# Third-group scores of a pair in 32-column tiles at once, and the first pair's second-group keys added up while x comes in

## The chip, the cores and the metric

The kernel runs on the 8 cores of one Trainium2 chip, one program on each core. The time is device microseconds of the slowest core, from the first to the last instruction and what lies around them. Three runs of the kernel before took 640.09, 640.31 and 640.45 us; the median is 640.31 us.

## The reference

Two layers over 1024 tokens of 1024 channels, in float32: an attention layer and a convolution layer. Only the attention layer is touched here. Each of 16 heads (64 channels) is attended three times, with queries and keys of three groups of projections; group g looks back over a window with a stride:

```python
WIN_DIL = ((128, 1), (512, 4), (2048, 16))
...
q = _apply_rope(qkv[:, :, 0], cos, sin)
k = _apply_rope(qkv[:, :, 1], cos, sin)
v = qkv[:, :, 2]
for g, (window, dilation) in enumerate(WIN_DIL):
    o_g, lse_g = _dilated_window_attention(q[:, :, g], k[:, :, g], v[:, :, g],
                                           dilation, window // dilation)
...
wts = jax.nn.softmax(jnp.stack(lses, axis=0), axis=0)
o = jnp.sum(wts[..., None] * jnp.stack(outs, axis=0), axis=0)
```

A query of the third group therefore needs only the keys of its own residue modulo 16, one of the second group those of its residue modulo 4.

## The kernel before, in words

Each core computes 128 tokens of its own with 32 ahead of them (160 queries) and all the keys that they need. Tokens are laid out by residue modulo 4 (`RES = 4` residues of `NL = 256` tokens, 40 queries in each). Heads go in 8 pairs (`HPAIRS`); one 128-row tile holds both heads of a pair. All engines (TensorE `PE`, its weight loads `PEld`, VectorE `DVE`, ScalarE `ACT`, GpSimd `POOL`, SyncE `SP` with its DMA queue) run an order written out by hand, and semaphores join them.

For each pair, `project(hp, c)` computes 11 chunks of projections (`CHUNK_LIST`), each a sum over 8 steps k of the 1024 channels. Key and value chunks use three float32r products for each k (`three_passes`: high x high, high x low, low x high; `IN_PARTS` says which tables of keys and queries are held so). The DVE multiplies keys and queries by the rotary tables (`turn`, `rotate_queries`), the POOL adds the halves (`rotate`). `scores(hp, s)` then computes for residue s the scores of both heads' 40 queries (80 rows, `NROW`): 288 columns of group 0 in three passes, 168 columns of group 1 in one float32 product, and all 256 keys of the residue for group 2 in three passes, although 3 of 4 are masked. `mask_and_max`, `exps` and `normalise` do the softmax over 712 columns on the DVE and ACT; `transpose(hp, s)` turns the result in 6 float32 transposes (4 of groups 0 and 1, L529, and 2 of group 2, L532), ACT copies them (`prob_copy`), and `times_v` multiplies by the values in column halves of the array (L548, L554). `transpose_v` (L505) turns the values. The two halves of a pair's attention lie between the projections of the next pair.

The prologue, `first_keys`, adds up the first two chunks of pair 0 as the eight tiles x[k] come in from memory. ACT makes each tile's high part (`h_hi`) and its square, DVE the low part (`low_part`, L1049) between the steps of the rotary angles; `sum_squares` (L577) adds the squares in four 32-row tiles of the output. The root of that sum scales the tables, and `spread` (L589) lays the tables out for all residues before DVE can turn the first keys. `turn_rstd` (L598 to L605) is a run of one-column products once, in pair 0. After the eighth pair come the mixing of the third group's values, the output product and the second layer.

## Time and profile before

| What | Value |
|---|---|
| median of three runs | 640.31 us (640.09 to 640.45) |
| the profiled execution | 639.39 us, span of its slowest core (core 3) 637.6 us |
| spans of the eight cores | 635.6 to 637.6 us |
| mean granted TensorE clock of the cores | 0.958 to 0.962 |
| pair loop, whole | about 41 to 437 us of the span |

Times in rows are us from the span's start. A matmul in float32 stands as two records in the trace (x8 is four products), one in float32r as one. Records of the PE overlap, since the next product starts while the last drains: the cost of a group of products is read from the end of what stood before it to its own end, not from its duration.

### The profile page before, as it was taken

The page shows a single profiled execution, that of the slowest core. Times are in us where ns is not written, and L with a number is a line of the kernel's source. Part 1 is how long each engine was busy: PE and PEld are TensorE (multiplying, and loading weights), DVE is VectorE, ACT ScalarE, POOL GpSimd, SP SyncE. Part 2 cuts the span into 40 slices and gives each one's busy share as a digit, 9 for nine tenths or more (in the row PEclk, how much of TensorE's full clock was granted, in tenths as well). Part 3 has the DMA queues.
Part 4 walks back from the last instruction along what each step waited for, and adds up shares of the span by engine and source line. Part 5 has one row for each costly group of instructions (what it writes and reads, how often), then busy time and mean ns, then how long its engine had stood idle before and what let it go on. Part 6 is the DMA issues. An engine that isn't in the chain of part 4 may idle for free. (4 is left out here: it accounts for less than half of the span.)

```text
span 637.6 us, 12292 instructions; the slowest of 8 cores (635.6 to 637.6 us)
## 1 busy us (share of the span) xinstructions
PE 618.7 (97%) x4688; PEld 581.5 (91%) x4688; DVE 391.8 (61%) x928; ACT 272.4 (43%) x683; POOL 243.3 (38%) x245
## 2 busy tenths in 40 slices
PE   6999999999999999999999999999999899999988
PEld 5589899999999999999999999998889898999988
DVE  4766297397387388388388488454550526994332
ACT  5743216307307307306306406257540534885431
POOL 3458255365365365365356256000000102992010
PEclk8999799999999999999999999999999998888878
DMA  8936013313313313313413413264779683767541
GB/s 236 317 121 195 6 61 103 101 59 104 105 54 102 111 54 98 115 47 98 121 44 99 125 43 103 90 177 141 215 214 284 218 247 127 210 198 230 169 133 34
DMA packets 24778, 84.65 MB, mean 133 GB/s; under 512 B 3056, under 2 KB 4752, under 8 KB 24592
## 3 DMA queue, kind: packets, MB, share of 16 engines
q1 hardware_dynamic: 24384, 83.73, 43.0%
q8 instruction: 38, 0.62, 0.4%
q10 hardware_dynamic: 336, 0.13, 0.2%
q14 instruction: 20, 0.16, 0.1%
HBM read 83.33 MB, written 0.52 MB: 132 GB/s over the span
## 5 line engine op out<-in xcount | busy, mean ns | idle before, releaser
L145 PE MATMUL all_bank_p<-layer_h_hi,all_w_hi 128*128 128x336 f32 (+2 forms) x480 | 166.6, 347 | 4.3 <-DVE layer_h_lo L1049 4.2
L146 PE MATMUL all_bank_p<-layer_h_lo,all_w_hi 128*128 128x336 f32 (+2 forms) x480 | 160.5, 334 | 0.0
L147 PE MATMUL all_bank_p<-layer_h_hi,all_w_lo 128*128 128x336 f32 (+2 forms) x480 | 160.2, 334 | 0.0
L193 POOL TENSOR_TENSOR all_w_lo<-all_w_raw,all_w_hi 128x1024 fp32r<-128x1024 f32 x39 | 93.3, 2392 | 116.0 <-ACT all_w_hi L187 116.0
L145 PEld LDWEIGHTS all_bank_p<-layer_h_hi,all_w_hi 128*128 128x128 f32 x480 | 91.1, 190 | 13.4 <-issue 6.9
L147 PEld LDWEIGHTS all_bank_p<-layer_h_hi,all_w_lo 128*128 128x128 f32 x480 | 91.1, 190 | 6.1
L146 PEld LDWEIGHTS all_bank_p<-layer_h_lo,all_w_hi 128*128 128x128 f32 x480 | 91.2, 190 | 5.0
L772 ACT ACTIVATE at_x_or_values_and_prob<-at_x_or_values_and_prob,at_bias 80x712 f32<-80x712 f32 x32 | 28.5, 892 | 144.0 <-DVE at_bias L1007 144.0
L956 DVE TENSOR_TENSOR at_rope_parts_or_mixed<-all_bank_p,all_sin 64x160 f32<-64x160 f32 (+3 forms) x120 | 69.5, 579 | 1.6
L953 DVE TENSOR_TENSOR at_rope_parts_or_mixed<-all_bank_p,all_cos 128x512 f32<-128x512 f32 (+2 forms) x37 | 27.4, 740 | 45.0 <-PE all_bank_p L147 39.8
L494 PE MATMUL all_bank_p<-all_h_queries,all_w_raw 128*128 128x160 f32 x368 | 54.5, 301 | 0.0
L898 POOL TENSOR_TENSOR at_keys_hi<-at_rope_parts_or_mixed 128x512 fp32r<-128x512 f32 (+1 forms) x24 | 26.9, 1120 | 64.9 <-DVE at_rope_parts_or_mixed L956 64.9
L494 PEld LDWEIGHTS all_bank_p<-all_h_queries,all_w_raw 128*128 128x128 f32 x368 | 50.7, 190 | 0.4 <-issue 0.4
L1559 POOL TENSOR_TENSOR ta_acc<-ta_acc,ta_tap 128x128 f32<-128x128 f32 x85 | 35.4, 455 | 37.5 <-ACT ta_tap L1465 37.5
L784 ACT ACTIVATE at_x_or_values_and_prob<-all_bank_t,at_rstd_of_keys 128x80 f32<-128x80 f32 (+1 forms) x128 | 30.8, 322 | 32.8 <-PE all_bank_t L532 32.3
L187 ACT ACTIVATE all_w_hi<-all_w_raw 128x1024 fp32r<-128x1024 f32 x40 | 42.1, 1054 | 3.4 <-PE all_bank_t L147 2.6
L1002 DVE TENSOR_TENSOR at_x_or_values_and_prob<-all_bank_s,layer_mask 80x288 f32<-80x288 f32 x32 | 14.5, 454 | 46.7 <-PE all_bank_s L147 46.3
L1548 POOL MEMSET ta_warm<- 128x1 f32 x1 | 0.1, 98 | 97.4 <-POOLq L429 97.4
L1652 DVE SCALAR_TENSOR_TENSOR all_bank_o<-ta_u,all_chan,all_bank_o 128x128 f32<-128x128 f32 x131 | 35.8, 348 | 0.0
L792 ACT ACTIVATE at_deep_prob<-all_bank_t,at_rstd_of_keys 64x20 f32<-64x20 f32 x128 | 34.8, 272 | 1.2
L1014 DVE TENSOR_SCALAR at_x_or_values_and_prob<-at_x_or_values_and_prob,at_den 80x712 f32<-80x712 f32 x32 | 31.9, 997 | 1.1
L1465 ACT ACTIVATE ta_tap<-ta_u,all_chan 128x128 f32<-128x128 f32 x85 | 30.0, 395 | 0.5 <-POOL ta_acc L1559 0.2
(250 smaller groups left out, 1195.2 us busy)
## 6 DMA issues: line engine op xcount, KB each, us to landing
all_w_raw<-w SPq DMA_DIRECT2D x136, 512.0 KB, 4.9
all_w_raw<-xt SPq DMA_DIRECT2D x8, 512.0 KB, 4.5
at_x_or_values_and_prob<-xk SPq DMA_DIRECT2D x5, 512.0 KB, 9.6
ta_pp_weights<-pw SPq DMA_DIRECT2D x1, 1024.0 KB, 9.1
all_h_queries<-xq SPq DMA_DIRECT2D x1, 640.0 KB, 10.0
all_cos<-xk SPq DMA_DIRECT2D x1, 512.0 KB, 13.0
all_sin<-xk SPq DMA_DIRECT2D x1, 512.0 KB, 14.2
at_deep_prob<-xk SPq DMA_DIRECT2D x1, 512.0 KB, 15.5
```

What stands on the lines that cost most here:

```text
L145: pe.matmul(out, lhs[0], rhs[0], start=first, stop=False)
L146: pe.matmul(out, lhs[0], rhs[1], start=False, stop=False)
L147: return pe.matmul(out, lhs[1], rhs[0], start=False, stop=last)
L187: act.activation(self.hi[n % NW][:], self.raw[SPLIT[n] % NRAW][:], ACT.Copy).then_inc(self.s_hi, 1)
L193: eng.tensor_tensor(self.lo[n % NW][:], self.raw[SPLIT[n] % NRAW][:], f(self.hi[n % NW][:]), ALU.subtract).then_inc(self.s_lo, 1)
L494: last = pe.matmul(out[:, 0:NQ], w.whole(i, k), keep.hq[:, k, :], start=k == 0, stop=k == KC - 1)
L784: act.activation(probT[0:rows, s % 2, i * NROW:(i + 1) * NROW], bank_t[0:rows, at + i * NROW:at + (i + 1) * NROW], ACT.Copy, scale=rcol[0: ...
L792: last = act.activation(to, source, ACT.Copy, scale=rcol[rows, r:r + 1])
L956: last = dve.tensor_tensor(by_sub_residue(sin_part[there, 0:n], c), by_age(src[here, 0:n], c), sin[here], ALU.mult)
L1014: dve.tensor_scalar(prob[s][:], prob[s][:], den[s][:], None, ALU.mult).then_inc(s_norm, 1)
L1559: pool.tensor_tensor(sums[n % 2][:], sums[n % 2][:], tap[g % len(tap)][:], ALU.add).then_inc(s_padd, 1)
L1652: dve.scalar_tensor_tensor(dst, src, wk, dst, ALU.mult, ALU.add).then_inc(s_dtap, 1)
```

## The change

The third group's scores leave `scores`. A new `third_scores(hp)` runs once in a pair, ahead of `scores(hp, 0)`: for each residue s and each sub-residue j of 4, one float32 product of 32 query rows (20 of them filled, both heads) with the 64 keys of that residue modulo 16, into rows 32j to 32j+32 of the output. Keys and queries of group 2 are no longer held in parts. All query tables, scores, masks and probabilities now have their rows by sub-residue in 32-row places (128 rows, the rest zero), so `scores` loads 128 columns of weights where it loaded 80, and a row of probabilities has 520 columns, not 712. `transpose` turns 116 rows with a permutation (`order`) that puts them back in order: 4 transposes as before and 1 of the third group, where there were 2, each with 116 moving columns. DVE adds the third group's mask once in a pair (`mask_third`), and POOL adds group 2's keys in 1 operation, not 3.

The order of chunks changes, so that the queries' chunks follow all keys of groups 2 and 1; `transpose(hp-1, 0)` and `(hp-1, 1)` each stand one chunk earlier. In the prologue, the weights K1 are loaded ahead of x[2]; constants and positions follow x[2] on SP's queue and no longer go out on ACT's; squares have three buffers, the third being the slot of the weights V1, which with the masks behind it is loaded once six squares are summed. `second_group(k)` adds up pair 0's chunks 2 and 3: k = 0, 1, 2 between the steps of the first chunks, k = 3 to 7 behind them.

```diff
-CHUNK_LIST = [("2a", 2, K2), ("2b", 2, K2), ("Q", 2, Q2), ("1a", 1, K1), ("1b", 1, K1), ("Q", 1, Q1), ("0", 0, K0), ("Q", 0, Q0),
+CHUNK_LIST = [("2a", 2, K2), ("2b", 2, K2), ("1a", 1, K1), ("1b", 1, K1), ("Q", 2, Q2), ("Q", 1, Q1), ("0", 0, K0), ("Q", 0, Q0),
...
-        IN_PARTS = (0, 2)
+        IN_PARTS = (0,)
...
                 for k in range(KC):
-                    if k == KC - 2:
+                    if k == 2:
                         w.load(sp, K1)
                     sp.dma_start(x[k], a.xk[k * P:(k + 1) * P, :]).then_inc(s_x[k], 16)
+                    if k == 2:
+                        sp.dma_start(keep.consts[:], a.consts).then_inc(s_consts, 16)
+                        for r in range(RES):
+                            sp.dma_start(pos_i[32 * r:32 * r + 32, :], a.pos[r, :].partition_broadcast(32)).then_inc(s_pos, 16)
...
+                def third_scores(hp):
+                    pe.wait_ge(s_rot, NKC * (hp + 1))
+                    pe.wait_ge(s_rotq, NG * (hp + 1))
+                    pe.wait_ge(s_qpad, NQPAD)
+                    wait(pe, s_mask3, hp)
+
+                    for s in range(RES):
+                        for j in range(SUB):
+                            rows = slice(j * PLACE, (j + 1) * PLACE)
+                            at = s * NL + j * DEEP
+                            last = pe.matmul(bank_s[rows, HALF + s * DEEP:HALF + (s + 1) * DEEP], queries[2][:, s, rows], keys[2][:, at:at + DEEP],
+                                             start=True, stop=True)
+                    last.then_inc(s_sc3, 1)
...
-                    for t in range(NPAIR):
-                        i = NTILE + t
-                        last = pe.transpose(bank_t[:, at + i * NROW:at + (i + 1) * NROW], prob[s][:, KX2 + t * P:KX2 + (t + 1) * P], square)
+                    last = pe.transpose(bank_t[:, at + NTILE * NROW:at + NTILE * NROW + SROW], prob_twice[s][0:SROW, :], square)
...
+                        if k % 2 == 1 and k < KC - 1:
+                            second_group(k // 2)
+                    for k in range(KC - 2, KC):
+                        sum_squares(k)
+                    for k in range(KC // 2 - 1, KC):
+                        second_group(k)
...
                 low_part(0)
+                low_part(1)
+                low_part(2)
                 dve.wait_ge(s_pos, 16 * RES)
```

The PE, at the first pair's first scores, before (bank_s holds scores; `at_keys_hi` and `_lo` are parts of keys):

```order
L147 MATMUL all_bank_o<-layer_h_hi,all_w_lo 128x336
L145 MATMUL all_bank_s<-at_keys_hi,at_queries_hi 80x288
L146 MATMUL all_bank_s<-at_keys_lo,at_queries_hi 80x288
L147 MATMUL all_bank_s<-at_keys_hi,at_queries_lo 80x288
L519 MATMUL all_bank_s<-at_keys,at_queries 80x168
L145 MATMUL all_bank_s<-at_keys_hi,at_queries_hi 80x256
L146 MATMUL all_bank_s<-at_keys_lo,at_queries_hi 80x256
L147 MATMUL all_bank_s<-at_keys_hi,at_queries_lo 80x256
L505 MATMUL all_bank_t<-all_ident,at_v_turned_in 128x128 x2
```

The same place of the changed kernel:

```order
L150 MATMUL all_bank_o<-layer_h_hi,all_w_lo 128x336
L554 MATMUL all_bank_s<-at_keys,at_queries 32x64 x16
L148 MATMUL all_bank_s<-at_keys_hi,at_queries_hi 128x288
L149 MATMUL all_bank_s<-at_keys_lo,at_queries_hi 128x288
L150 MATMUL all_bank_s<-at_keys_hi,at_queries_lo 128x288
L541 MATMUL all_bank_s<-at_keys,at_queries 128x168
L530 MATMUL all_bank_t<-all_ident,at_v_turned_in 128x128 x2
```

The three passes of 256 columns are gone from each of a pair's four scores, and 16 products of 32 rows by 64 columns stand once ahead of the first.

The DVE in the prologue of the changed kernel (`layer_h_lo` is the low part of x[k]; L1135 to L1142 are the first steps of the angles):

```order
L1126 SCALAR_TENSOR_TENSOR layer_h_lo<-at_x_or_values_and_prob,all_chan,layer_h_hi 128x1024 x3
L1135 CAST at_rope_parts_or_mixed<-at_rope_parts_or_mixed 128x256
L1136 TENSOR_SCALAR at_rope_parts_or_mixed<-at_rope_parts_or_mixed,all_consts 128x256
L1138 TENSOR_SCALAR at_rope_parts_or_mixed<-at_rope_parts_or_mixed 128x256 x2
L1140 TENSOR_SCALAR at_rope_parts_or_mixed<-at_rope_parts_or_mixed 128x256 x2
L1142 TENSOR_SCALAR at_rope_parts_or_mixed<-at_rope_parts_or_mixed 128x256 x2
L1126 SCALAR_TENSOR_TENSOR layer_h_lo<-at_x_or_values_and_prob,all_chan,layer_h_hi 128x1024
```

Before, the low parts of x[1] and x[2] stood between these steps; now all eight operations of the angles stand between the low parts of x[2] and x[3].

## Rows read from the trace of the kernel before

**Rows 1.** The page, part 1: busy us of PE.

```profile
PE 618.7 (97%) x4688; PEld 581.5 (91%) x4688; DVE 391.8 (61%) x928; ACT 272.4 (43%) x683; POOL 243.3 (38%) x245
```

**Rows 2.** Stretches: us, busy of PE PEld DVE ACT POOL, clock, DMA.

```profile
200.00:250.00 50.00, 50.00 (x374) 47.30 (x374) 33.59 (x74) 18.27 (x51) 25.63 (x17) 1.00 0.31 97
72.00:74.00 2.00, 2.00 (x10) 1.70 (x11) 0.00 (x0) 0.00 (x0) 1.78 (x1) 0.50 0.00 0
```

**Rows 3.** Timeline of PE, one residue's scores: start us, us, instruction.

```profile
212.70 0.29 PE L147 MATMUL all_bank_s<-at_keys_hi,at_queries_lo 128*80 128x288 f32 x1
212.82 0.45 PE L519 MATMUL all_bank_s<-at_keys,at_queries 128*80 128x168 f32 x2
213.35 0.28 PE L147 MATMUL all_bank_s<-at_keys_hi,at_queries_lo 128*80 128x256 f32 x1
```

**Rows 4.** Timeline of PE, four 32-column tiles in the prologue, and what stands around.

```profile
17.85 0.40 PE L146 MATMUL all_bank_p<-layer_h_lo,all_w_hi 128*128 128x512 f32 x1
18.09 0.39 PE L147 MATMUL all_bank_p<-layer_h_hi,all_w_lo 128*128 128x512 f32 x1
18.41 0.64 PE L577 MATMUL all_bank_o<-all_gated,all_ones 128*32 128x256 f32 x8
18.98 0.50 PE L145 MATMUL all_bank_p<-layer_h_hi,all_w_hi 128*128 128x512 f32 x1
```

**Rows 5.** Stretches of 10 ns, L577 alone: busy (records at work) of PE, PEld.

```profile
18.44:18.45 0.01, 0.01 (x4) 0.01 (x7) 1.00 0.00 0
18.66:18.67 0.01, 0.01 (x8) 0.00 (x0) 1.00 0.99 410
```

**Rows 6.** Timeline of PE, products with the values in column halves.

```profile
197.28 0.50 PE L548 MATMUL all_bank_o<-at_x_or_values_and_prob 128*64 128x80 f32 x8
197.61 0.61 PE L554 MATMUL all_bank_o<-at_x_or_values_and_prob 128*64 128x40 f32 x16
```

**Rows 7.** Timeline of PE, transposes of 80 and of 128 moving columns.

```profile
201.26 0.29 PE L147 MATMUL all_bank_p<-layer_h_hi,all_w_lo 128*128 128x288 f32 x1
201.39 0.44 PE L529 MATMUL all_bank_t<-all_ident,at_x_or_values_and_prob 80*128 80x80 f32 x4
201.67 0.30 PE L532 MATMUL all_bank_t<-all_ident,at_x_or_values_and_prob 80*128 80x80 f32 x2
...
218.28 0.28 PE L147 MATMUL all_bank_s<-at_keys_hi,at_queries_lo 128*80 128x256 f32 x1
218.40 0.60 PE L505 MATMUL all_bank_t<-all_ident,at_v_turned_in 128*128 128x128 f32 x4
```

**Rows 8.** Timeline of DVE and PE, pair 3: last reads ahead of the second transposes.

```profile
239.04 0.48 DVE L994 COPY at_x_or_values_and_prob<-all_bank_t 128x128 f32<-128x128 f32 x2
242.54 0.44 PE L529 MATMUL all_bank_t<-all_ident,at_x_or_values_and_prob 80*128 80x80 f32 x4
```

**Rows 9.** Timeline of PE in the prologue, its idle time in brackets.

```profile
27.90 0.48 PE L145 MATMUL all_bank_p<-layer_h_hi,all_w_hi 128*128 128x512 f32 x1 [0.18 <-DVE layer_h_lo L1049]
34.18 1.10 PE L589 MATMUL all_bank_t<-at_v_turned_in,at_x_or_values_and_prob 128*128 128x256 f32 x4 [1.27 <-DVE at_v_turned_in L1082]
```

**Rows 10.** Timeline in the prologue: x[4], x[5] arrive; issues; high part, angles, low part.

```profile
15.78 0.82 POOL L918 TENSOR_SCALAR all_h_queries<-at_x_or_values_and_prob,all_chan 128x160 f32<-128x160 f32 x1 [0.90 <-DMA at_x_or_values_and_prob<-xk]
17.51 0.92 POOL L918 TENSOR_SCALAR all_h_queries<-all_cos,all_chan 128x160 f32<-128x160 f32 x1 [0.92 <-DMA all_cos<-xk]
1.17 2.14 ACTq L804 DMA_DIRECT2D at_rope_parts_or_mixed<-pos  x4
16.19 1.14 ACT L815 ACTIVATE layer_h_hi<-at_x_or_values_and_prob,all_chan 128x1024 fp32r<-128x1024 f32 x1
13.46 0.73 DVE L1060 TENSOR_SCALAR at_rope_parts_or_mixed<-at_rope_parts_or_mixed 128x256 f32<-128x256 f32 x2
16.34 1.27 DVE L1049 SCALAR_TENSOR_TENSOR layer_h_lo<-at_x_or_values_and_prob,all_chan,layer_h_hi 128x1024 fp32r<-128x1024 f32 x1
```

**Rows 11.** Timeline of DVE, first mask of pair 0, behind the last rotation.

```profile
62.48 0.46 DVE L1002 TENSOR_TENSOR at_x_or_values_and_prob<-all_bank_s,layer_mask 80x288 f32<-80x288 f32 x1 [4.76 <-PE all_bank_s L147]
```

More of the change, by code:

```diff
@@ L558, in first_keys, with second_group @@
                 def first_keys():
+                    def second_group(k):
+                        if k == 0:
+                            pe.wait_ge(w.s_lo, 2)
+                        for c in (2, 3):
+                            last = three_passes(pe, like(bank_of(0, c)[:, 0:SIZES[c]], c), w.parts(1, k), [chosen(part[:, k, :], c) for part in h],
+                                                k == 0, k == KC - 1)
+                            if k == KC - 1:
+                                last.then_inc(w.s_mm, 1)
                     pe.wait_ge(w.s_lo, 1)
@@ L817, in _ @@
                         i = k - LAG
-                        wait(act, s_sum, i - 1)
-                        act.activation(squares[i % 2], x[i], ACT.Square).then_inc(s_sq, 1)
+                        wait(act, s_sum, i - 2)
+                        act.activation(squares[i % 3], x[i], ACT.Square).then_inc(s_sq, 1)
                 act.wait_ge(s_consts, 16)
@@ L906, in _ @@
                 pool.memset(keep.ones[:], 1.0).then_inc(s_const, 1)
+                for table in (*map(f, (part[:] for part in queries[0])), queries[1][:], queries[2][:]):
+                    pool.memset(by_place(table)[:, :, FILLED:], 0.0).then_inc(s_qpad, 1)
                 pool.memset(keep.ident[:], 0.0).then_inc(s_ident, 1)
@@ L975, in rotate_queries @@
                         for e in range(2):
-                            at, mine = slice(e * NQL, (e + 1) * NQL), keep.consts[:, 5 + e:6 + e]
-                            last = dve.scalar_tensor_tensor(queries[g][1][:, :, at], like(q_straight, c), mine, f(queries[g][0][:, :, at]),
-                                                            ALU.mult, ALU.subtract)
+                            at, mine = slice(e * NQD, (e + 1) * NQD), keep.consts[:, 5 + e:6 + e]
+                            high, low = (by_place(part[:])[:, :, at] for part in queries[g])
+                            last = dve.scalar_tensor_tensor(low, q_sum, mine, f(high), ALU.mult, ALU.subtract)
                     last.then_inc(s_rotq, 1)
@@ L1729, in score_mask @@
     own = RES * np.arange(NL)
-    tq = own[ATQ:]
-    by_sub = np.arange(NL).reshape(DEEP, SUB).T.reshape(-1)
+    by_sub = own.reshape(DEEP, SUB).T
     def mask(tk, shift, dilation, reach):
-        d = tq[:, None] - tk[None, :] + shift
-        ok = (d >= 0) & (d <= reach) & (d % dilation == 0) & (tk + start >= 0)[None, :]
-        return np.tile(np.where(ok, np.float32(0), np.float32(NEG)), (2, 1))
-    return (np.concatenate([mask(own[AT0:], shift, 1, 128) for shift in range(RES - 1, -RES, -1)], axis=1),
-            np.concatenate([mask(own[AT1:], 0, 4, 512), mask(own[by_sub], 0, 16, 2048)], axis=1))
+        rows = np.zeros((SUB, PLACE, tk.shape[-1]), np.float32)
+        for j in range(SUB):
+            keys = tk[j] if len(tk) == SUB else tk[0]
+            d = own[ATQ + j::SUB][:, None] - keys[None, :] + shift
+            ok = (d >= 0) & (d <= reach) & (d % dilation == 0) & (keys + start >= 0)[None, :]
+            rows[j, 0:FILLED] = np.tile(np.where(ok, np.float32(0), np.float32(NEG)), (2, 1))
+        return rows.reshape(SUB * PLACE, -1)
+    return (np.concatenate([mask(own[None, AT0:], shift, 1, 128) for shift in range(RES - 1, -RES, -1)], axis=1),
+            np.concatenate([mask(own[None, AT1:], 0, 4, 512), mask(by_sub, 0, 16, 2048)], axis=1))
 def constants(core):
```

146 lines of the change are left out of this document (90 added, 56 removed).

## The prediction

> **What bounds the kernel now.** I read the page first: the PE is busy 618.7 us of a span of 637.6, the other engines 61% and less [rows 1]. Then stretches. In the pair loop the PE is busy 50.00 of 50 us at the full clock, and DVE, ACT and POOL have from a third to two thirds of the time free [rows 2]. So in that loop nothing that DVE, ACT or POOL save shortens anything, and every product's time counts. Only then the PE's timeline, for what one group of products costs. There the duration in a row misleads, because records overlap; I take ends (start plus duration) and subtract the end of what stood before.
>
> **Third group, removed.** In one residue's scores the group-1 product ends at 212.82 + 0.45 = 213.27, the last third-group pass at 213.35 + 0.28 = 213.63 [rows 3]: 0.36 us. Four in a pair, eight pairs: 32 x 0.36 = 11.5 us taken from the PE, 1.44 a pair.
>
> **Third group, added.** Sixteen products of 64 columns in 32-column tiles, 32 records, are not in this trace; I build their price. A float32 record streams 168 columns in half of 0.28 us (from 212.70 + 0.29 = 212.99, the end of the pass ahead, to 213.27) [rows 3], so 0.83 ns a column and 0.053 us for 64. Do four tiles run together? The sum of squares has exactly such tiles, with 256 columns: four records are at work within 18.44 and eight at 18.66, each four in different tiles [rows 5], and the group of 8 records runs from 18.48 (end of the product ahead) to 19.05 [rows 4]. One after another they would stream 8 x 0.213 = 1.7 us. So tiles overlap; the next plain product ends at 19.48, 0.43 after, where such products otherwise follow every 0.24 (17.85, 18.09) [rows 4]. All told the burst costs 19.48 - 18.48 - 0.24 = 0.76 us for two rounds of 0.213, so about 0.34 us go into entering and leaving the tiles. The change makes four residues of two records, eight rounds. What a change of weights costs a round shows in the products with the values: L548 ends at 197.78, L554 at 198.22, 16 records in two tiles, eight rounds, 0.055 us each where the stream of 40 columns is 0.033 [rows 6]. That is 0.022 a round. I take 8 x (0.053 + 0.022) + 0.34 = 0.94 us a pair, 7.5 us in all. Bounds: below, no cost for the change of weights, 0.77 a pair; above, each record as dear as one of L554 (0.44 / 16 = 0.0275), 32 x 0.0275 + 0.34 = 1.22; farthest, no overlap at all, 32 x 0.053 + 0.34 = 2.05. I lie nearer the lower end, since L577 is the row with the same tile width, and there the second round's weights were loaded ahead.
>
> **Transposes.** A residue has 5 instead of 6, but each moves 116 columns, not 80. Six of 80 end at 201.97, the product ahead at 201.55: 0.42, 0.070 each. Four of 128 end at 219.00, the one ahead at 218.56: 0.44, 0.110 each [rows 7], also where only 72 columns are stationary. A line between them gives 0.100 at 116. So 5 x 0.100 - 0.42 = +0.08, and 32 times that is +2.6 us. This step costs, although it takes a transpose away. Bounds: 5 x 0.070, if the stationary side set the price, is 32 x -0.07 = -2.2 us; 5 x 0.110 is +4.2 us. The two groups have the same stationary width for the most part and differ in the moving one, which speaks for the line.
>
> **Scores of groups 0 and 1** load 128 columns of weights for 80. A projection product with 128 columns and 288 moving is followed by the next after 0.13 us, a score product with 80 after 0.12 [rows 3, 7]: 0.
>
> **The other engines.** DVE gets one more mask a pair but masks, reduces and normalises 520 columns for 712; POOL loses four operations of 512 columns a pair, ACT's exponent shrinks. All of it lies beside a PE that is never idle here: 0. The reordering moves the second transposes of a pair ahead by a chunk of queries, 16 records of 160 columns at 0.83 ns, 2.1 us. They wait for DVE's last read of turned values: it ended at 239.52, the transposes started at 242.54 [rows 8], so 3.0 us of slack, of which 2.1 go: 0, and 0.9 us remains, more since DVE's work ahead of it shrinks. If DVE were later by more, each pair would wait by the excess. Q2's chunk stands later, and its weight slot and K1's behind it in SP's queue come free later by two chunks; the DMA share is 0.31 in the loop [rows 2], 0. `third_scores` waits for the rotations that `scores(hp, 0)` behind it waited for at the same place, and for a mask of a pair ago: 0.
>
> **The prologue.** The PE's list is the same, only moved, so it can gain only idle time: 0.18 us and 1.27 us, the latter for the scaled tables [rows 9]; the five `second_group` steps behind the sums of squares, 30 products of 336 columns, 0.24 x 336/512 = 0.16 us each, 4.7 us, now cover that. It can lose in two places. K1's 512 KB ahead of x[2] shifts x[2] to x[5] by one slot, 17.51 - 15.78 = 1.7 us [rows 10]. The five small DMAs cost SP about 0.5 us of issue each (2.14 for four) ahead of x[3] [rows 10], issued then by about 7 us, long before its data can come (15.8). x[2] takes the slot of x[3], near 14.1, since x[4] came at 15.78; ACT's high part and DVE's low part of it (1.14 and 1.27 us) end near 16.6. The PE, with `second_group(0)` behind its steps 0 and 1, wants it at about 17.2: no wait. But then DVE has eight angle operations of some 0.35 us ahead of the low part of x[3] [rows 10], which so ends near 20.5. The PE began step 3 at 18.98 [rows 4]; it now has one burst of squares less ahead of it (0.76) and six products of 0.16 more, so it is there at 19.2 to 19.4: a new idle time of about 1.1 us. Later low parts, one in about 2 us, keep ahead of steps that now cost 2.2 us and 3.1 in turn. V1 and the masks, in SP's queue ahead of the next pair's weights, wait for six summed squares (about 31 us); the first mask stands at 62.48 [rows 11]: 0. The sums of squares end about 4 us later, and spreads and table reads come some 3 us later; a last wait of about 0.1 stands ahead of the chunk of group-0 keys, which shares a bank with them. Sum: -1.45 + 1.1 + 0.1, about -0.3 us. The late tables push DVE's rotations of pair 0 from an end at 62.48 - 4.76 = 57.7 [rows 11] to about 60.2; the PE, whose first score ended near 62.4 and is there a good us earlier, wants them at about 60.9. Just covered; cover gone, each us late is a us lost once. Bounds for the prologue: -1.5 (low part in time) to +2.
>
> **Sum.** -11.5 + 7.5 + 2.6 - 0.3 = -1.7 us. The profiled execution took 639.39 us, 1.8 more than its span, and 0.9 less than the median; a difference carries over, so 640.3 - 1.7 = 638.6 us.
>
> **Rivals.** Where a measurement tells from no change by about 0.2%, that is 1.3 us.
>
> First, *records pace like L554*: the new products cost 1.22 a pair. Then a pair is -1.44 + 1.22 + 0.32 = +0.10, in all +0.8 - 0.3 = +0.5: 640.8 us, within 0.2%. For it: L554 is the trace's only run of many short records in tiles. Against: its tiles load 64 columns, and four tiles here can hide one another's loads. The Trainium skill (TensorE: Matmul & The Clock Gate, section "Wait — 56ns, not 53.3ns?") has matmuls start no closer than about 25 ns however small they are; by it, an estimate, 32 x 25 ns + 0.34 is 1.14 us a pair, and the sum about 0. The trace speaks against that floor across tiles, for within 0.05 us of their start four products of L577 were at work.
>
> Second, slower: *the four tiles take turns*, as the weights must change 32 times and each tile waits for the one before. Then 2.05 a pair: (-1.44 + 2.05 + 0.32) x 8 - 0.3 = +7.1, 647.4 us. It decides from 1.12 + 0.04 us a pair for no gain, from about 1.3 for a loss over 0.2%. For it: in L554 two tiles together are hardly faster (0.055) than twice the stream of one (0.067). Against: L577's overlap.
>
> Third, *transposes don't lengthen*: -2.2 instead of +2.6, -6.5 in all: 633.8 us.
>
> Fourth, *the prologue waits*: DVE's rotations come later than the PE wants them, +2 instead of -0.3: 640.9 us. Then the second part of the change does not do what it says: the idle time at 34 us is filled and comes back as waits for low parts and rotations.
>
> The PE's clock stands at half behind `turn_rstd` (granted 0.50, so 1.2 of 2.4 GHz, at 72 to 74 us; ahead of it stand only the one-column products) [rows 2]; that run is unchanged, and when the clock falls there could differ by a us in either sign.
>
> **How the numbers follow.** Forecast 0.42, pace of L554 0.26, tiles in turn 0.10, transposes unchanged 0.10, prologue 0.12. Faster by over 0.2%: forecast and third, 0.52. Within: most of the first and two thirds of the fourth, 0.30. Slower: tiles in turn, and the rest of those two, 0.18. The range leaves out tiles in turn and half of the third: 635.5 to 642.0; the forecast's own is 637.2 to 639.0.
>
> **What would show it.** The 16 products of a pair: 0.94 us from the end ahead to the next plain product's, less one pitch; a residue's transposes 0.50 us; nothing of third-group passes; no idle PE at 34 us but about 1 us near 19 to 20; PE reaching pair 0's first scores 0.3 us earlier. Wrong, if the tiles' bursts come out over 1.1 us, if the PE waits for DVE or ACT in the loop, or if a pair's clock drops after the burst.

## The result and the profile after

The changed kernel takes 633.14 us (median of 9 runs, 631.9 to 634.58), the kernel before on the same chip 640.48 us: a ratio of 0.9886, 95% interval 0.9874 to 0.9898. So it is 7.3 us faster. The prediction was 638.6 us with a range from 635.5; the time lies below it. A second measurement of both, on another chip, gives 0.9897 (0.988 to 0.9914), 6.6 us. In some executions the cores of one half of the chip run at a lower clock and longer; times here and below are medians of all executions, while ratios and their intervals leave those out, and where the two differ the ratio counts. The profiled execution took 633.3 us; its slowest core is core 2, span 631.5 us. The sizes below are those of profiled executions.

The page, part 1, of the kernel after:

```profile
PE 614.2 (97%) x4816; PEld 575.1 (91%) x4816; DVE 379.7 (60%) x952; ACT 267.8 (42%) x683; POOL 202.9 (32%) x220
```

PE has 4.5 us less to do than before [rows 1] with 128 more matmul records; DVE loses 12 us, POOL 40, and in the pair loop PE never waited for either (in the prologue it did, see below). The stretches show the same picture as [rows 2] in the loop, and another one behind `turn_rstd`. Stretches of core 2 (us, busy of PE PEld DVE ACT POOL, clock, DMA share, GB/s):

```profile
200.00:250.00 50.00, 50.00 (x392) 47.08 (x391) 33.41 (x80) 19.38 (x58) 20.53 (x15) 1.00 0.33 92
70.00:72.00 2.00, 2.00 (x20) 1.86 (x20) 0.00 (x0) 0.05 (x1) 1.87 (x1) 0.89 0.04 8
72.00:74.00 2.00, 2.00 (x6) 1.54 (x5) 0.00 (x0) 0.00 (x0) 0.49 (x1) 0.50 0.00 0
74.00:76.00 2.00, 2.00 (x8) 1.56 (x8) 0.00 (x0) 0.00 (x0) 0.00 (x0) 0.76 0.00 0
```

PE is still busy without a gap in the loop, so there every microsecond is one of products. At 74 to 76 us the mean granted clock is 0.76, as it comes back within that stretch; before it was 0.50 there:

```profile
70.00:72.00 2.00, 2.00 (x22) 1.96 (x22) 0.18 (x1) 1.35 (x3) 0.57 (x1) 0.62 0.00 0
74.00:76.00 2.00, 2.00 (x6) 1.52 (x6) 0.00 (x0) 0.00 (x0) 0.00 (x0) 0.50 0.00 0
```

(those two rows are of core 3 of the kernel before). Cores differ in this: before, six cores stay at half clock until 75.6 to 77.3 us and two for half as long; after, it is four and four.

**The burst.** The timeline of PE, core 2, where the third group's scores stand, ahead of the first residue's others:

```profile
208.65 0.31 PE L149 MATMUL all_bank_p<-layer_h_lo,all_w_hi 128*128 128x336 f32 x1
208.81 0.32 PE L150 MATMUL all_bank_p<-layer_h_hi,all_w_lo 128*128 128x336 f32 x1
209.05 0.65 PE L554 MATMUL all_bank_s<-at_keys,at_queries 128*32 128x64 f32 x32
209.64 0.40 PE L148 MATMUL all_bank_s<-at_keys_hi,at_queries_hi 128*128 128x288 f32 x1
209.88 0.30 PE L149 MATMUL all_bank_s<-at_keys_lo,at_queries_hi 128*128 128x288 f32 x1
210.01 0.29 PE L150 MATMUL all_bank_s<-at_keys_hi,at_queries_lo 128*128 128x288 f32 x1
```

Read it as the prediction read L577 in [rows 4]: the product ahead ends at 209.13, the next plain product at 210.04, and one pitch of 0.135 us (209.88 to 210.01) comes off: 0.775 us for 32 records. That is the lower bound of the forecast, 0.77; the forecast was 0.94.

**The transposes**, on the same core, to be held against [rows 7]:

```profile
197.75 0.30 PE L150 MATMUL all_bank_p<-layer_h_hi,all_w_lo 128*128 128x288 f32 x1
197.88 0.56 PE L568 MATMUL all_bank_t<-at_rows_in_order,at_x_or_values_and_prob 116*128 116x116 f32 x4
198.28 0.26 PE L569 MATMUL all_bank_t<-at_rows_in_order,at_x_or_values_and_prob 116*128 116x116 f32 x1
198.38 2.35 PE L519 MATMUL all_bank_p<-all_h_queries,all_w_raw 128*128 128x160 f32 x16
200.56 0.56 PE L568 MATMUL all_bank_t<-at_rows_in_order,at_x_or_values_and_prob 116*128 116x116 f32 x4
200.96 0.26 PE L569 MATMUL all_bank_t<-at_rows_in_order,at_x_or_values_and_prob 116*128 116x116 f32 x1
200.99 0.38 PE L148 MATMUL all_bank_p<-layer_h_hi,all_w_hi 128*128 128x288 f32 x1
```

From the end of the product ahead (198.05) to the end of the fifth transpose (198.54) are 0.49 us, where 0.50 was forecast.

**The prologue.** Where PE waited, on core 2 and then on core 0 (idle time and its releaser in brackets; L1126 is `low_part`, L196 makes the low part of the weights K1):

```profile
9.60 0.48 PE L148 MATMUL all_bank_p<-layer_h_hi,all_w_hi 128*128 128x512 f32 x1 [1.62 <-DVE layer_h_lo L1126]
11.69 0.47 PE L148 MATMUL all_bank_p<-layer_h_hi,all_w_hi 128*128 128x512 f32 x1 [0.45 <-DVE layer_h_lo L1126]
15.56 0.42 PE L148 MATMUL all_bank_p<-layer_h_hi,all_w_hi 128*128 128x336 f32 x1 [2.23 <-POOL all_w_lo L196]
```

```profile
15.05 0.42 PE L148 MATMUL all_bank_p<-layer_h_hi,all_w_hi 128*128 128x336 f32 x1 [0.20 <-POOL all_w_lo L196]
19.71 0.47 PE L148 MATMUL all_bank_p<-layer_h_hi,all_w_hi 128*128 128x512 f32 x1 [1.27 <-DVE layer_h_lo L1126]
```

The last row is the idle time that the prediction put at 1.1 us near 19 to 20 us, for the low part of x[3]. Six of the eight cores have it (1.26 to 2.03 us, the product behind it starting at 19.5 to 20.2); cores 2 and 3 don't, because they were late themselves (first products of x[3] at 20.3 and 20.4): they had waited 1.7 and 2.2 us for K1 and ran at half clock from 16.5 and 17.0 us on. The wait of 1.27 us for the tables at 34 us [rows 9] is gone on every core. A wait that the prediction didn't have stands at 15 us on four of the cores, for the low part of K1.

The wait for x[3] is the one that decides. From the first product of x[3] to pair 0's scores PE needs 41.07 to 41.19 us on seven of the eight cores, and 41.09 to 41.18 on all eight in the second measurement, whatever they waited for before it. So on a core that still waits for x[3], the earlier wait for K1 costs nothing. Before the change the same piece took 42.3 to 42.8 us, with 1.3 to 1.7 us of idle time in it, and began about 1 us earlier (median 18.8 us against 20.0 and 19.7).

**Where the time went.** Four marks on PE's timeline divide the span: the first group-1 score product of pair 0, that of pair 1, that of pair 7, and the first product of the mixing. The slowest core of each profile, in us (the second column of after is the second measurement):

| Stage | before, core 3 | after, core 2 | again, core 5 | forecast of the difference |
|---|---|---|---|---|
| start to pair 0's scores | 61.54 | 61.58 | 60.98 | +0.64 |
| pair 0's scores to pair 1's | 55.32 | 53.55 | 53.57 | -0.18 |
| six more pairs | 287.94 | 285.04 | 285.04 | -1.08 |
| pair 7's scores to the mixing | 31.06 | 29.70 | 29.71 | -1.12 |
| the rest | 201.74 | 201.63 | 201.61 | 0 |
| span | 637.6 | 631.5 | 630.9 | -1.7 |

The forecast's terms are set in here as they fall between the marks: one burst of 0.94 lies ahead of the first mark, so the first row is -0.3 + 0.94; after the last pair's mark there are four removed passes and four dearer residues of transposes, -1.44 + 0.32. The median over the cores is 61.4 before, 61.1 and 60.8 after in the first row; the burst of 0.775 in it deducted, the prologue gained 1.1 to 1.4 us where 0.3 was forecast. The six pairs are a clean measurement: 47.99 to 48.02 a pair before, 47.51 after on every core. Added up from each record's start to the next one's, a pair is (core 3 before, core 2 after, mean of the six, us):

| Products | before | after |
|---|---|---|
| scores of groups 0 and 1, and before of group 2 | 4.13 | 2.86 |
| the burst | | 0.58 |
| transposes of probabilities | 1.58 | 1.85 |
| transposes of values | 0.84 | 0.77 |
| queries' chunks | 6.61 | 6.64 |
| all other chunks | 33.08 | 33.07 |
| products with the values | 1.74 | 1.74 |
| pair | 47.99 | 47.51 |

In this reckoning the burst's 0.775 us is 0.58 in its own row, 0.10 in the chunk ahead of it (3.88 instead of 3.78) and 0.11 in the scores' first passes behind it (0.51 instead of 0.40).

### The profile page after: what moved, and what is told of

Its sections match the earlier page's. It is cut to its first block and busy times, and to the rows that moved or that the text cites. A ratio compares the mean times of both kernels' runs of the same rounds, so it can differ in the third digit from the quotient of the medians.

```text
span 631.5 us, 12630 instructions; the slowest of 8 cores (618.6 to 631.5 us)
## 1 busy us (share of the span) xinstructions
PE 614.2 (97%) x4816; PEld 575.1 (91%) x4816; DVE 379.7 (60%) x952; ACT 267.8 (42%) x683; POOL 202.9 (32%) x220
## 5 line engine op out<-in xcount | busy, mean ns | idle before, releaser
L148 PE MATMUL all_bank_p<-layer_h_hi,all_w_hi 128*128 128x336 f32 (+2 forms) x488 | 168.3, 345 | 4.3 <-POOL all_w_lo L196 2.2
L149 PE MATMUL all_bank_p<-layer_h_lo,all_w_hi 128*128 128x336 f32 (+2 forms) x488 | 162.3, 333 | 0.0
L150 PE MATMUL all_bank_p<-layer_h_hi,all_w_lo 128*128 128x336 f32 (+2 forms) x488 | 162.3, 333 | 0.0
L196 POOL TENSOR_TENSOR all_w_lo<-all_w_raw,all_w_hi 128x1024 fp32r<-128x1024 f32 x39 | 92.9, 2382 | 134.7 <-ACT all_w_hi L190 134.6
L825 ACT ACTIVATE at_x_or_values_and_prob<-at_x_or_values_and_prob,at_bias 128x520 f32<-128x520 f32 x32 | 23.4, 730 | 139.0 <-DVE at_bias L1082 139.0
L956 POOL TENSOR_TENSOR at_keys<-at_rope_parts_or_mixed 128x512 f32<-128x512 f32 (+1 forms) x32 | 34.8, 1096 | 78.0 <-DVE at_rope_parts_or_mixed L1017 78.0
L519 PE MATMUL all_bank_p<-all_h_queries,all_w_raw 128*128 128x160 f32 x352 | 50.4, 300 | 0.0
L519 PEld LDWEIGHTS all_bank_p<-all_h_queries,all_w_raw 128*128 128x128 f32 x352 | 48.3, 190 | 0.0
L190 ACT ACTIVATE all_w_hi<-all_w_raw 128x1024 fp32r<-128x1024 f32 x40 | 42.1, 1054 | 4.8 <-DMA all_w_raw<-w 3.8
L1392 PE MATMUL all_bank_t<-ta_y,all_w_raw 128*128 128x160 f32 (+1 forms) x192 | 29.8, 321 | 0.0
L1392 PEld LDWEIGHTS all_bank_t<-ta_y,all_w_raw 128*128 128x128 f32 x192 | 29.1, 217 | 0.0
```

What stands on the lines that cost most here:

```text
L148: pe.matmul(out, lhs[0], rhs[0], start=first, stop=False)
L149: pe.matmul(out, lhs[0], rhs[1], start=False, stop=False)
L150: return pe.matmul(out, lhs[1], rhs[0], start=False, stop=last)
L190: act.activation(self.hi[n % NW][:], self.raw[SPLIT[n] % NRAW][:], ACT.Copy).then_inc(self.s_hi, 1)
L196: eng.tensor_tensor(self.lo[n % NW][:], self.raw[SPLIT[n] % NRAW][:], f(self.hi[n % NW][:]), ALU.subtract).then_inc(self.s_lo, 1)
L519: last = pe.matmul(out[:, 0:NQ], w.whole(i, k), keep.hq[:, k, :], start=k == 0, stop=k == KC - 1)
```

## The experiments

Ratios are to the kernel before, with the 95% interval; edits are to the changed kernel. Those of one group ran on one chip: first the changed kernel again, then three with it.

**The changed kernel again**, no edit.

> The changed kernel once more, as the reference for the runs beside it on one chip. Both theories expect the ratio of before, about 0.989, so some 7.3 us less than the kernel before, and a third-group burst of 0.78 us a pair.

Measured 633.0 us, 0.9897 (0.988 to 0.9914). It sets the reference for the stages, in the table above.

**The filling undone.** Pair 0's chunks 2 and 3 are no longer added up while x comes in, but around the table work as before.

```diff
-                        if k % 2 == 1 and k < KC - 1:
-                            second_group(k // 2)
...
-                    for k in range(KC // 2 - 1, KC):
-                        second_group(k)
...
+                        project(hp, 2)
...
+                        project(hp, 3)
```

> The changed kernel with the second group of the first pair no longer added up in the gaps: chunks 2 and 3 stand again around the spreads, as in the kernel before; loads, buffers and the order of DMAs stay. Theory (filled idle time is what the prologue gained): 1.3 us of idle PE come back ahead of the first spread and the time is 1.3 to 2 us longer than the changed kernel's. Rival (the prologue gained because constants and positions no longer go out first on ACT's queue, so that x comes sooner): the PE waits less ahead of x[2] without the filling, and the time is within 0.5 us of the changed kernel's.

Measured 634.11 us, 0.9906 (0.9888 to 0.9924): in the interval of the changed kernel. The stages see more: pair 0's scores come at 61.6 us (median of the cores), 0.8 later. The expected wait for the tables did not come back, because in the new order of chunks the first group-1 chunk already stands ahead of `spread`. PE's waits, core 3:

```profile
15.94 0.47 PE L148 MATMUL all_bank_p<-layer_h_hi,all_w_hi 128*128 128x512 f32 x1 [2.22 <-DVE layer_h_lo L1123]
19.60 0.47 PE L148 MATMUL all_bank_p<-layer_h_hi,all_w_hi 128*128 128x512 f32 x1 [1.45 <-DVE layer_h_lo L1123]
```

The filling therefore works in the waits for low parts of x, not in the wait at 34 us for which it was credited. What it saves is `second_group(0)`, six products of about 0.16 us that are done while PE would wait for x[3]: from the first product of x[3] to pair 0's scores it is 41.1 us with the filling and 42.0 to 42.2 without it (seven of eight cores; the eighth, 44.1, runs at half clock just then). The later steps of `second_group` only change places.

**The burst twice.**

```diff
-                    for s in range(RES):
+                    for s in [*range(RES), *range(RES)]:
```

> The third group's 16 small products are computed twice in a row in each pair, with the same result. Theory (four tiles run together and a change of weights costs nothing): eight more rounds of 0.053 us a pair without new edges, 0.43 us, in all 3.4 us more than the changed kernel. Rival of the prediction (a change of weights costs 0.022 a round): 8 x 0.60 = 4.8 us more. Tiles in turn would be 13.6 us more.

Measured 635.66 us, 0.9939 (0.9925 to 0.9952). The six pairs take 287.72 us, 2.68 more: 0.447 a pair for 32 more records. Timeline of PE, core 4:

```profile
209.45 0.32 PE L150 MATMUL all_bank_p<-layer_h_hi,all_w_lo 128*128 128x336 f32 x1
209.70 1.10 PE L554 MATMUL all_bank_s<-at_keys,at_queries 128*32 128x64 f32 x64
210.73 0.40 PE L148 MATMUL all_bank_s<-at_keys_hi,at_queries_hi 128*128 128x288 f32 x1
```

Eight rounds of four tiles cost 0.056 us each; their columns alone stream in 0.053. Entering and leaving the tiles costs the remaining 0.775 - 0.447 = 0.33 us, which the prediction had as 0.34 from [rows 4]. So the weight change of 0.022 us a round, taken from L554 in [rows 6], is nearly all missing: at most 0.003 is left for it. Four tiles in turn would have added 1.7 us a pair; that rival is excluded.

**`turn_rstd` in four parts**, the first at the old place and each of the others behind a later group of scores or chunk, so that the one-column products don't stand together.

```diff
-                def turn_rstd():
+                def turn_rstd(part):
...
-                    for s in range(RES):
+                    for s in (part,):
...
+                        if hp == 1:
+                            turn_rstd(1)
...
-                        turn_rstd()
+                        turn_rstd(0)
```

> The 26 one-column products of the first pair are no longer one run: a quarter of them stands at the old place and a quarter each behind the next scores and projections. Theory (the run lets the PE's clock fall, and its length is the cause): no stretch at half the clock around 70 to 76 us, pair 0 shorter by 1.5 to 2.5 us and the time by as much. Rival (the clock falls for another reason, or falls for four short ones too): half clock stays, no gain or a loss.

Measured 631.64 us, 0.9877 (0.9861 to 0.9893); the interval still touches that of the changed kernel, so the proof lies in the stages. Its stretches, core 3:

```profile
68.00:70.00 2.00, 2.00 (x10) 1.64 (x9) 0.22 (x2) 1.25 (x3) 0.67 (x1) 1.00 0.00 0
70.00:72.00 2.00, 2.00 (x11) 1.59 (x10) 0.00 (x0) 0.00 (x0) 1.73 (x1) 1.00 0.04 8
72.00:74.00 2.00, 2.00 (x13) 1.77 (x12) 0.68 (x1) 0.00 (x0) 0.00 (x0) 1.00 0.00 0
```

The clock never falls, and pair 0's stage is 51.99 to 52.01 us on all eight cores, against 53.34 to 54.82 in the changed kernel. The half clock thus costs 1.3 to 2.8 us there; before, where this stage took 54.17 to 55.37 us, it cost about 1.7 to 2.9 (steady pairs are 0.48 longer there). Products of 512 columns follow one another every 0.43 us at half clock and every 0.24 at the full one, which is where the time goes.

The second group ran on another chip, with a median of 640.76 us for the kernel before.

**Constants and positions back on ACT's queue.**

```diff
-                    if k == 2:
-                        sp.dma_start(keep.consts[:], a.consts).then_inc(s_consts, 16)
-                        for r in range(RES):
-                            sp.dma_start(pos_i[32 * r:32 * r + 32, :], a.pos[r, :].partition_broadcast(32)).then_inc(s_pos, 16)
...
+                act.dma_start(keep.consts[:], a.consts).then_inc(s_consts, 16)
+                for r in range(RES):
+                    act.dma_start(pos_i[32 * r:32 * r + 32, :], a.pos[r, :].partition_broadcast(32)).then_inc(s_pos, 16)
```

> The changed kernel with the constants and positions issued first on ACT's queue again, as in the kernel before; all else as changed. Theory (their many small pieces delayed the first weights and x[0] before): the PE's first product of keys starts some 0.9 us later (10.3 to 11.2 us, median of the cores), and the first scores 0.5 to 0.9 us later; the time is longer by that. Rival (the earlier start is spent in the wait for K1's low part anyway): first scores and time unchanged within 0.3 us.

Measured 634.38 us, 0.9924 (0.9906 to 0.9941). The two timelines of ACT say how, first of the changed kernel, then of this one (both core 3, the high parts of the first weights and of x[0]):

```profile
4.99 1.06 ACT L190 ACTIVATE all_w_hi<-all_w_raw 128x1024 fp32r<-128x1024 f32 x1 [2.76 <-DMA all_w_raw<-w]
7.49 1.15 ACT L865 ACTIVATE layer_h_hi<-at_x_or_values_and_prob,all_chan 128x1024 fp32r<-128x1024 f32 x1 [1.45 <-DMA at_x_or_values_and_prob<-xk]
```

```profile
1.16 1.89 ACTq L853 DMA_DIRECT2D at_rope_parts_or_mixed<-pos  x4
6.14 1.06 ACT L190 ACTIVATE all_w_hi<-all_w_raw 128x1024 fp32r<-128x1024 f32 x1 [1.56 <-DMA all_w_raw<-w]
8.96 1.15 ACT L864 ACTIVATE layer_h_hi<-at_x_or_values_and_prob,all_chan 128x1024 fp32r<-128x1024 f32 x1 [1.76 <-DMA at_x_or_values_and_prob<-xk]
```

ACT is idle ahead of both and waits for the transfers themselves: it is not the issuing that delays. The five small transfers (3.5 KB of constants and four of 32 KB of positions), out at the same time as the first large ones, bring x[0] 1.5 us later here; over the cores PE's first product starts at a median of 11.3 us, not 10.2 (the changed kernel's profile of the first group), and pair 0's scores come at 61.9, not 60.8 us (61.1 in its first profile).

**The old order of chunks**, with the filling undone.

```diff
-CHUNK_LIST = [("2a", 2, K2), ("2b", 2, K2), ("1a", 1, K1), ("1b", 1, K1), ("Q", 2, Q2), ("Q", 1, Q1), ("0", 0, K0), ("Q", 0, Q0),
+CHUNK_LIST = [("2a", 2, K2), ("2b", 2, K2), ("Q", 2, Q2), ("1a", 1, K1), ("1b", 1, K1), ("Q", 1, Q1), ("0", 0, K0), ("Q", 0, Q0),
```

> The changed kernel with the filling undone and also the old order of chunks and transposes (queries of group 2 ahead of the keys of group 1, transposes 0 and 1 a chunk later). To be set against the run with only the filling undone. Theory (the new order puts two float32 chunks side by side and saves a change between float32r and float32 products): the seven pair periods are each 0.10 to 0.15 us longer, six of them 285.04 + 0.8 us. Rival (the order costs nothing, and the unexplained part of a pair lies in the scores): 285.04 within 0.1 us.

Measured a ratio of 0.9954 (0.993 to 0.9977). My theory of the order falls: I thought that it saved a change between float32 and float32r products in every pair, but the six pairs take 285.04 us on two cores, to a hundredth what the changed kernel takes, and 285.43 to 285.69 on the six others. What the order does is in the prologue: scores at 63.1 us (median), 1.5 later than with the filling alone undone, and the old wait is back (core 3):

```profile
35.89 1.10 PE L638 MATMUL all_bank_t<-at_v_turned_in,at_x_or_values_and_prob 128*128 128x256 f32 x4 [1.27 <-DVE at_v_turned_in L1156]
```

So the new order of chunks alone hides the 1.27 us, and `second_group` isn't needed for it; whether `second_group` would hide it in the old order was not run. What six cores lose, up to 0.11 us a pair, stands in the rows in the two chunks of 288 columns (3.31 and 3.38 us on core 2 where core 0 has 3.25 and 3.31); why on these cores stays open.

**K1 a step later**: its load stands ahead of x[3] and not of x[2], ACT and POOL make its parts a step later, and `second_group(0)` stands behind step 3.

```diff
-                    if k == 2:
+                    if k == 3:
...
-                        if k % 2 == 1 and k < KC - 1:
-                            second_group(k // 2)
+                        if k in (3, 5):
+                            second_group((k - 3) // 2)
```

> The changed kernel with the filling one step later: K1 is loaded behind x[2], its parts are made a step later, and second_group stands behind steps 3 and 5 and then for k = 2 to 7 behind the sums. Theory (the changed prologue loses 2.2 us in the wait for K1's low part, and the half clock behind it): that wait is gone, the clock falls less, and the first scores come 1 to 2 us sooner, at about 59.5 us. Rival (the PE then waits as long for the low parts of x): first scores within 0.5 us of 61.0.

Measured 635.99 us, 0.9945 (0.9926 to 0.9964), so slower than the changed kernel, and my theory falls. PE and stretches of core 3:

```profile
13.19 0.77 PE L148 MATMUL all_bank_p<-layer_h_hi,all_w_hi 128*128 128x512 f32 x1 [1.09 <-DVE layer_h_lo L1126]
20.54 0.47 PE L148 MATMUL all_bank_p<-layer_h_hi,all_w_hi 128*128 128x512 f32 x1 [1.71 <-DVE layer_h_lo L1126]
```

```profile
12.00:14.00 2.00, 0.91 (x3) 0.75 (x3) 1.54 (x2) 1.69 (x2) 1.22 (x1) 0.50 1.05 330
14.00:16.00 2.00, 2.00 (x6) 1.54 (x6) 1.93 (x5) 1.88 (x3) 0.50 (x1) 0.50 1.04 334
```

The wait for K1 is gone, but the one for the low part of x[3] is 1.0 to 3.4 us long, and its end is about where it was (19.5 to 20.5 us). The scores come at 63.2 us, 2.4 later, and the rows say why. Nothing of the second group is now done ahead of x[3], so from there to the scores it is 42.1 us on the two cores whose clock is full behind that wait, as with the filling undone; on the other six it is 43.5 to 43.6, with the granted clock at 0.50 for a time behind 19.5 to 21.2 us. Over 10 to 25 us the mean granted clock is 0.66 to 0.89 here, and 0.77 to 1.00 in the changed kernel.

**The same with `turn_rstd` split.**

```diff
-                    if k == 2:
+                    if k == 3:
...
-                        turn_rstd()
+                        turn_rstd(0)
```

> The later filling together with the one-column products split in four. Both gains should add if they are what their theories say: first scores as with the later filling alone, pair 0 at 52.0 us, and the time shorter than with the split alone by what the later filling gives, 0 to 2 us: 629.5 to 631.5 us against a kernel before of 639.3.

Measured 633.99 us, 0.9915 (0.9897 to 0.9933): 2.0 us below the kernel without the split, with pair 0's stage again at 51.99. The split gives its gain with this prologue too.

The third group ran on a third chip, with a median of 640.05 us for the kernel before.

**The fifth transpose twice.**

```diff
-                    last = pe.transpose(bank_t[:, at + NTILE * NROW:at + NTILE * NROW + SROW], prob_twice[s][0:SROW, :], square)
+                    for _ in range(2):
+                        last = pe.transpose(bank_t[:, at + NTILE * NROW:at + NTILE * NROW + SROW], prob_twice[s][0:SROW, :], square)
```

> The changed kernel with the third group's transpose of each residue done twice into the same place, one more transpose of 116 columns in each of 32. The prediction priced such a one at 0.100 us, so 32 x 0.10 = +3.2 us and 0.40 a pair. Rival (a transpose of 116 costs what one of 80 did, 0.070): +2.2 us, 0.28 a pair. The pair period of 47.51 us shows it directly.

Measured 635.31 us, 0.9936 (0.9915 to 0.9958). The six pairs take 287.44 us on all cores, 2.40 more, for 24 residues: 0.100 us for one transpose of 116 moving columns, to the digit what the line between 80 and 128 gave. The moving side sets the price, and the rival that transposes don't lengthen falls.

**The low parts of x[3] and x[4] first** on DVE: that of x[3] ahead of the steps of the angles, that of x[4] between the first of them.

```diff
                 low_part(2)
+                low_part(3)
                 dve.wait_ge(s_pos, 16 * RES)
...
+                low_part(4)
...
-                    low_part(3 + n)
+                    low_part(5 + n)
```

> The changed kernel with DVE's low parts of x[3] and x[4] ahead of the steps of the angles that now stand before them, and those of x[5] to x[7] spread over the later steps. Theory (the step of the prediction that the low part of x[3] is late holds, and costs a wait near 18 to 20 us, on some cores with a fall of the clock): the wait shrinks from 1 to 1.7 us to under 0.5, and the first scores come 0.7 to 1.5 us sooner than 60.8. Rival (the PE would wait for K1's low part and x anyway, and the sum of the waits stays): first scores within 0.3 us.

Measured 631.42 us, 0.9878 (0.9844 to 0.9913). Pair 0's scores come at 59.6 us (median), 1.2 earlier. On five of the cores PE waits no more for x[3]; on the others it still does, but earlier, as on core 6:

```profile
18.82 0.47 PE L148 MATMUL all_bank_p<-layer_h_hi,all_w_hi 128*128 128x512 f32 x1 [0.93 <-DVE layer_h_lo L1126]
```

From x[3] to the scores it is 41.15 to 41.20 us again on every core, so what came off came off ahead of it. This puts the price of the late low part at about 1.2 us, where the prediction had 1.1.

**Both: low parts first and `turn_rstd` split.**

```diff
+                low_part(3)
...
-                        turn_rstd()
+                        turn_rstd(0)
```

> Low parts first, together with the one-column products split in four (pair 0 at 52.0 us). If both theories hold, the fastest kernel of this study: 1.4 us below the changed kernel for the split and 0.7 to 1.5 more, 630 to 631 us where the kernel before takes 639.3; ratio 0.986 to 0.987. If low parts first gives nothing, the ratio of the split alone, 0.988.

Measured 629.86 us, 0.984 (0.9795 to 0.9885): the fastest version, about 10 us below the kernel before, with scores at 59.7 us and pair 0's stage at 51.99 to 52.01. Of the 10 us some are chance: in its profile the last stage takes the slowest core 199.7 us, where before and after the change it is 201.6 to 201.7.

**`turn_rstd` split, again on this chip**, the edit as above.

> The split of the one-column products alone once more, on the same chip as the two beside it. Expected as in its first run: pair 0 at 52.0 us on all cores, ratio about 0.988, so that the run with low parts first is compared on one chip.

Measured 630.18 us, 0.9844 (0.9807 to 0.988). Between this and the last the intervals overlap, so the low parts' gain on top of the split is seen in the stages (59.7 against 60.8 us) and not in the times.

## Why the prediction was wrong, by its own steps

The sign was right, and so was the mechanism in the loop: PE's product time bounds it, the third group gets cheaper there, the transposes dearer. The size was not: -1.7 us forecast, -6.1 and -6.7 between the slowest cores' spans, and -7.3 and -6.6 by the ratios. Three terms failed: the burst's price for a change of weights, the prologue, where PE's earlier start was left out, and the clock, left out of the sum. Point by point:

- **Third group, removed: right.** Three of the four distances between a pair's group-1 score products shrank by 0.35 us (4.94, 7.06 and 6.85 before; 4.59, 6.71 and 6.50 after). 0.36 was forecast.
- **Third group, added: the term was mis-sized.** 0.775 us a pair, not 0.94, that is 1.3 us over eight pairs. The step that failed is "what a change of weights costs a round shows in the products with the values". It was read from two tiles of 64 columns with 40 moving; in four tiles of 32 with 64 moving it is at most 0.003 and not 0.022 us, as the doubled burst shows. The edge cost of 0.34 from L577 was right. The rival *records pace like L554* falls, and with it the floor of 25 ns of the Trainium skill (TensorE: Matmul & The Clock Gate, section "Wait — 56ns, not 53.3ns?") when it is applied across tiles: the section has matmuls start no closer than about 25 ns, and here 32 more records cost 0.447 us, 14 ns each. The measurement decides.
- **Transposes: right for the piece, too dear for the pair.** A transpose costs 0.100 us and a residue's group ends 0.49 us after the product ahead, both as forecast. But the pair grew less than 4 x 0.08 = 0.32: -0.48 = -1.42 + 0.775 + 0.16 (1.42 is four times 0.355). That is 0.04 a residue, 1.3 us less than forecast over eight pairs. Part of it is seen at the exit: the next float32r product starts 0.43 us after the first transpose (200.56 to 200.99), where it was 0.38 before, so +0.05; only ahead of a float32 product is it 0.50 against 0.42. Half of the groups stand ahead of each, which gives 0.26 a pair, and the table of starts has the same (1.58 to 1.85). The other 0.10 isn't in the transposes. By that table it lies where groups meet: the transposes of values lose 0.08, being followed now by a float32r chunk and not by the queries' float32 one, the other chunks lose 0.10 beside what the burst adds to one of them, and the queries' chunks gain 0.03; against this stand 0.03 for the scores with 128 rows and 0.02 more for the burst than its 0.775. Ends of groups were compared where starts of the next product count.
- **Scores with 128 columns of weights, the other engines, the second transposes: right,** but for 0.03 us a pair in the scores. PE has no wait in the loop, 50.00 of 50 us.
- **The prologue: direction right, a gain left out.** 1.1 to 1.4 us gained and not 0.3. "It can gain only idle time: 0.18 us and 1.27 us" looked behind the first product alone. There PE isn't idle less (median 1.6 us before, 1.8 and 2.6 after); the gain is that it starts earlier, at 10.2 and not 11.0 us. The wait for the low part of x[3] was right (1.27 us at 19.7, forecast 1.1 near 19 to 20), it sets the end of the prologue, and undoing its cause gave 1.2 us back. "Small DMAs cost SP about 0.5 us of issue each" was right (0.47 us, and 2.35 for the other four), but only their issue was counted on the queue that they went to; that, sent first on ACT's queue, they delayed the first large transfers on SP's is worth 0.8 to 1.1 us and was missing. `second_group(0)` had "no wait" because I looked for x[2] alone: it waited up to 2.23 us for the low part of K1, which costs time only on the two cores that then have no wait for x[3]. The cover of the 1.27 us was real, but the chunk order gives it without `second_group` too. The prediction had no word on the clock in the prologue: over 10 to 25 us its mean is 0.77 to 0.89 before and 0.77 to 1.00 after, and since the wait for x[3] comes last it moved the scores on few cores only (most on core 1, to 62.7 us).
- **The clock behind `turn_rstd`: named, priced at "a us in either sign" and left out of the sum.** On the slowest cores it gave 1.3 us (pair 0's stage -1.77, of which -0.48 is any pair's). That is mostly luck: the stage takes 53.3 to 53.6 us on cores with a short time at half clock and 54.5 to 54.8 on those with a long one, four of each in either profile after the change; before the change it was 54.2 on two cores and 55.1 to 55.4 on six, core 3 among them, while the slowest cores after the change are of the short kind. Short against short and long against long, the stage lost 0.5 to 0.7 us, hardly more than any pair. The split shows that the whole of the half clock costs 1.3 to 2.8 us. Which cores get the short one, and why, stays open.
- **The rest: as forecast on the slowest core** (201.73 against 201.64 us).
- **The rivals.** None came true. *Transposes don't lengthen* gave 633.8 us, close to what was measured, but that is luck: the doubled transpose excludes its mechanism. *Tiles in turn* and *records pace like L554* are excluded by the doubled burst. Of *the prologue waits* the waits for low parts are real and DVE's rotations were in time; the sum of it still came out as a gain.

Added up for the slowest core of the second measurement: the pairs -4.0 (0.775 for the first burst, -0.48, -2.9 and -1.36 for the stages behind it) where -1.4 was forecast; the prologue -1.3 (60.98 - 0.775 against 61.54) where -0.3 was; the clock -1.3 where 0 was; the rest -0.1. Together -6.7. Of the 5.0 us that were missed, half is the loop's, 1.0 the prologue's and 1.3 the clock's.

## What to carry to other kernels

Short products in several column tiles cost what their columns stream in parallel plus one fixed edge for entering and leaving, so many residues belong into one burst; double the burst to separate the two, since a slope from tiles of another width is no price for these. Read a group of products by the start of the product behind it as well as by its own end. In a prologue that waits for transfers, look first at which small ones are out ahead of the first large one, then at what stands on each engine ahead of the operation that the bottleneck wants next, parts of weights included. Of several waits in a row the last one decides: measure from its end to the next mark, and the ones before it show what they are worth.

## What the runs showed of the hardware that was not expected

- A run of 26 one-column products takes the granted clock of TensorE to 0.50 (1.2 of 2.4 GHz) near its end: on the cores of the profiles before and after, the fall comes between 2.6 us before the end of the run and 1.1 us behind it, and the clock is back at 1.00 by 78.5 us. The same products in four places, with wide ones between, leave it at 1.00 on all eight cores.
- Four float32 products of 64 columns in four 32-column tiles take 0.056 us together, 0.003 above the stream of one, beside 0.33 us once for entering and leaving the tiles.
- Five transfers of 3.5 to 32 KB beside the first of 512 KB delay these by 1.1 to 1.5 us (core 3 of two profiles).
- From about 530 us on the granted clock is 0.81 on some cores and 1.00 on others of one execution. After the change, cores 2 and 0:

```profile
540.00:560.00 20.00, 20.00 (x125) 20.00 (x125) 19.86 (x79) 17.82 (x54) 18.93 (x46) 0.81 0.70 205
```

```profile
540.00:560.00 20.00, 19.34 (x145) 18.91 (x144) 19.85 (x79) 16.95 (x51) 18.99 (x46) 1.00 0.74 225
```

The rest of the kernel takes 201.63 us on core 2 and 189.49 us on core 0. In the profile of before all eight cores are slow there (199.8 to 201.7 us). The slowest core decides, and it is at 0.81 both before and after, so this is no part of the difference; but twelve microseconds lie in it, and why some cores are spared stays open.
